# Expert weights of a two-layer MoE trunk: fixed transfers for all 32 experts, GpSimd gathers for overflow, next stage's weights issued behind them

## The chip, the cores and the metric

The kernel runs on one core of a Trainium2 chip. The metric is device time in microseconds, the median of several executions. Before the change it was 1186.57 us (three runs, 1174.49 to 1190.48). One further execution was profiled; every row below comes from it.

## What is computed

Two layers work on 544 tokens (512 prompt, 32 sample) of width 1024, all in float32. Layer 0 has a gated linear attention and pooling mixer, layer 1 a latent attention and gMLP mixer. Each mixer is followed by a mixture of experts: per token one group out of four, then the top two of the group's eight experts.

```python
def hier_moe(h, wg, bg, we, be, w1, w3, w2):
    ...
    g_sel = jnp.argmax(g_logits, axis=-1)
    top_v, top_i = lax.top_k(e_logits, TOP_K)
    gate = jax.nn.softmax(top_v, axis=-1) * g_prob[:, None]
    eid = g_sel[:, None] * EXPERTS_PER_GROUP + top_i
    y = grouped_experts(x, eid, gate, w1, w3, w2)
...
    hid = jax.nn.silu(xb @ w1[e]) * (xb @ w3[e])
    y = (hid @ w2[e])
...
hp = layernorm(ALPHA * hp + hier_moe(hp, *mw), ln_ffn_g[layer], ln_ffn_b[layer])
```

An expert has three matrices of 1 MB (w1 and w3 of 1024x256, w2 of 256x1024). A layer thus reads 96 MB of expert weights. On these inputs the reference's routing gives no expert of layer 0 more than 62 rows; in layer 1 expert 19 gets 78 and expert 22 gets 69.

## The kernel before

The kernel is a sequence of stages, each a block in which every engine has its own program: the even mixer with the experts of layer 0, the odd mixer with the experts of layer 1, and a last combination with its layer norm (`combine_last`). Between blocks the engines meet at a barrier.

**Experts by pairs.** Each expert has 64 slots for rows; experts are worked two at a time, so pair b is experts 2b and 2b+1 on 128 partitions. Pairs 0 to 15 are the 32 experts. Rows beyond 64 of an expert go to overflow blocks, which form pairs 16 and up: none in layer 0, one (pair 16, two blocks, 14 and 5 rows) in layer 1. `PEELED` is 15: pairs 0 to 14 are written out, and a loop of run-time length runs from pair 15 to `end`, which the routing computes into `meta` (semaphore `d_meta`).

**TensorE, per pair:** the up-products (L1894, w1 and w3, counted by `h_ps`), the transposes of the next pair's rows (L1887, `xT_ps`) and of the hidden rows (L1900), the down-products (L1907, w2, counted by `y_ps`). VectorE copies the result out (L1989, `y_sb`).

**SyncE (SP), the weights.** w1 and w3 go into four slots (`first`, `SLOT13` = 4; `load13`, four transfers of 1 MB), w2 into two (`second`, `SLOT2` = 2; `load2`, two of 1 MB). For b = 4 to 14 SP waits for `h_ps` of pair b-4 and issues `load13(b)`, then for `y_ps` of pair b-4 and issues `load2(b-2)`; after that `load2(13)` and `load2(14)`. Then it waits for `d_meta` and runs the loop from pair 15, where it reads the experts' numbers and the counts to wait for from `meta` and `need` into registers, and issues `load13` and `load2` with register addresses.

**GpSimd (POOL), the rows.** Per pair one gather of the rows of a coming pair (L1846) and one scatter of the result (L1852), each an indirect DMA with one index per partition; an index above the bound moves no row. In the loop from pair 15 it copies the index column first, and at the end of each turn waits until gather and scatter have landed. The block ends when its last scatter has landed.

**The odd mixer** combines the experts of layer 0 with its own norm. SP issues `y_rows` of tile 0, w of column group 0, tile 1, w of groups 1 and 2 (three parts, 1664, 2048 and 2048 KB), then `ffn_g`, `ffn_b`; ScalarE's queue issues `ffn_gT` and `ffn_bT` (4 KB each, 4 bytes a piece) first. VectorE sums and normalises tile 0, TensorE turns it (L1235) between two runs of idle products that keep it busy (L209), ScalarE scales it by `ffn_gT`, `ffn_bT` (L970, `turned_z`), TensorE multiplies it by w (L1208, `project`).

**`combine_last`** issues `y_rows` of tile 0, then the norm's `ffn_g` and `ffn_b` (512 KB each), then tiles 1 to 4.

Of the kernel before, what the change touches and what calls it, by code (L numbers as in the profile page):

```python
# [13 lines left out]
P = 128  # L14
# [40 lines left out]
def constant_table():  # L55
# [13 lines left out]
    put(c, "pairs", np.tile(np.arange(OVER // 2)[None, :] * 2.0, (P, 1)))  # L69
    put(c, "fills", np.tile(np.arange(9)[None, :] * SLOTS, (P, 1)))  # L70
# [22 lines left out]
    groups = {"all": ["ident"], "route": ["tri_strict", "tri_incl", "ones", "iota", "valid", "assignment0", "assignment1", "fills", "pairs"],  # L93
# [757 lines left out]

def odd_mixer(nc, S, W):
# [3 lines left out]
    FIRST, FW = [0, AW, AW + MW], [AW, MW, MW]  # L856
    KPOS = [0, 128, 256, 384, SEQ + PAST]
    if True:
        front, late, back = (Span(nc, "m1_", MAP["first"] + i * W13, MAP["first"] + (i + 2) * W13) for i in (0, 2, 4))
# [8 lines left out]
        with Stage(nc, "m1w_") as wc, ExitStack() as inner:  # L868
            w = [front(f"w{c}", [P, KT, FW[c]]) for c in range(3)]
            xT = front("xT", [P, KT, TOK])  # L870
            w_in = [wc.sem(f"w_in{c}") for c in range(3)]
# [3 lines left out]
            ws = front("ws", [P, 4, P])  # L875
# [47 lines left out]
            def _(sp):  # L923
                win = D["w_in_odd"][0].rearrange("(k p) n -> p k n", p=P)

# [6 lines left out]
                def load_w(c):  # L932
                    sp.dma_start(w[c], win[:, :, FIRST[c]:FIRST[c] + FW[c]]).then_inc(w_in[c], 16)
# [22 lines left out]
            def _(act):  # L956
# [616 lines left out]
def moe(nc, S, W):  # L1573
# [4 lines left out]
    if True:  # L1578
        sb = rest(nc, L, INDEX)
        meta = sb("meta", [1, 64], I32)  # L1580
        need = sb("need", [1, 64], I32)
# [3 lines left out]
        scur = sb("e_scur", [P, 1], I32)  # L1585
        xg = rest(nc, L, 0)("e_xg", [P, 2, DM])
# [4 lines left out]
        if True:  # L1591
# [23 lines left out]
            row, tmp1 = kept("r_row", [1, OVER]), kept("r_tmp1", [1, OVER])  # L1615
# [8 lines left out]
            BASE_PS, BEND_PS, OVER_PS, MORE_PS = bank[6][:, 256:256 + NE], bank[6][0:NE, 300:301], bank[6][0:1, 320:320 + OVER], bank[6][0:SLOTS, 384:384 + OVER]  # L1624
# [53 lines left out]
            def vector(dve):  # L1678
                V = nc.vector

                def link(ins):
                    dve.wait_ge(dch.sem, dch.inc(ins))
# [107 lines left out]
                link(V.tensor_scalar(tmp1, row, float(NE), None, ALU.is_lt))  # L1790
# [14 lines left out]
        if True:  # L1805
# [13 lines left out]
            def sync(sp):  # L1819
# [400 lines left out]
```

## Time and profile before

| | us |
|---|---|
| median of three runs | 1186.57 |
| lowest, highest | 1174.49, 1190.48 |
| the profiled execution | 1182.24 |
| its span, first to last instruction | 1180.4 |
| TensorE busy in the span | 1028.3 (87%) |
| VectorE, ScalarE, GpSimd busy | 386.9, 218.9, 120.7 |
| moved by DMA | 276.70 MB, mean 234 GB/s |

Spans are read off four views: the page's 40 slices of 29.5 us, the waits by engine, the timeline of single instructions, and the windows, which give each engine's busy time in a stretch. In the timeline a row is: start, duration, engine, line, operation, output<-inputs, shape, count, and in brackets the idle time before it with what ended it. The experts of layer 0 run from 294 to 533 us, those of layer 1 from 874 to 1136.

### The profile page before, as it was taken

What the parts mean: (1) busy time and instruction counts of PE and PEld (TensorE: products, weight loads), DVE (VectorE), ACT (ScalarE), POOL (GpSimd) and SP (SyncE); (2) the same over time, 40 slices, a digit from 0 to 9 for tenths busy, and PEclk for the clock granted to TensorE, in tenths of its full rate; (3) what the DMA queues carried; (4) which work ended last, traced back from release to release, by engine and by line L of the source; (5) the groups of instructions that cost most, each with busy time, mean ns of one, the idle gap of its engine ahead of it and who ended that gap; (6) DMA issues with size and microseconds to landing.
All of it is one profiled execution on the core that took longest, in us unless ns stands there. A gap on an engine that the chain in (4) does not pass through costs nothing. (4 is left out here: it accounts for less than half of the span.)

```text
span 1180.4 us, 11907 instructions
## 1 busy us (share of the span) xinstructions
PE 1028.3 (87%) x4504; PEld 514.9 (44%) x4504; DVE 386.9 (33%) x1141; ACT 218.9 (19%) x523; POOL 120.7 (10%) x102
## 2 busy tenths in 40 slices
PE   6999999998998878896999879999889977888777
PEld 4444555457343223345555446554654322323322
DVE  0022225756111111125266454564731111111117
ACT  2222112021211111010333532121111111001100
POOL 0000000001111111113143220000011111111100
PEclk9999899997999899898999979999879989989988
DMA  9600007058799999857600029100859999997743
GB/s 329 263 2 1 1 1 296 1 187 353 311 417 420 419 421 420 332 237 266 213 10 3 4 73 352 66 19 19 330 196 418 419 420 420 421 412 305 291 158 154
DMA packets 66455, 276.70 MB, mean 234 GB/s; under 512 B 18930, under 2 KB 22995, under 8 KB 39968
## 3 DMA queue, kind: packets, MB, share of 16 engines
q1 hardware_dynamic: 50528, 252.99, 53.3%
q0 software_dynamic: 9856, 17.91, 4.1%
q10 hardware_dynamic: 6016, 5.06, 1.5%
q8 instruction: 35, 0.57, 0.2%
q14 instruction: 20, 0.16, 0.0%
HBM read 269.02 MB, written 24.72 MB: 249 GB/s over the span
## 5 line engine op out<-in xcount | busy, mean ns | idle before, releaser
L1894 PE MATMUL bank<-first,l_e_xT 128*64 128x512 f32 x1056 | 234.4, 596 | 7.9 <-DMA first<-in_expert_w 7.9
L1907 PE MATMUL bank<-second,l_e_hidT 128*64 128x512 f32 x528 | 144.6, 698 | 57.0 <-DMA second<-in_expert_w 53.5
L1894 PEld LDWEIGHTS bank<-first,l_e_xT 128*64 128x64 f32 x1056 | 81.0, 138 | 154.8 <-issue 154.7
L712 PE MATMUL bank<-m_w,m_xT 128*128 128x512 f32 x256 | 115.1, 605 | 1.5 <-ACT m_xp L522 1.5
L1989 DVE COPY l_e_y<-bank 128x512 f32<-128x512 f32 x66 | 45.7, 692 | 176.1 <-PE bank L1907 176.1
L1907 PEld LDWEIGHTS bank<-second,l_e_hidT 128*64 128x64 f32 x528 | 43.8, 159 | 134.4 <-issue 77.5
L1980 DVE TENSOR_TENSOR l_e_hid<-l_e_sil,bank 128x256 f32<-128x256 f32 x33 | 13.9, 421 | 227.5 <-ACT l_e_sil L1957 227.5
L1208 PE MATMUL bank<-m_w,m_xT 128*128 128x512 f32 (+1 forms) x192 | 80.9, 576 | 7.8 <-ACT m_xT L970 7.8
L1957 ACT ACTIVATE l_e_sil<-bank 128x256 f32<-128x256 f32 x33 | 12.7, 385 | 388.9 <-PE bank L1894 388.9
L712 PEld LDWEIGHTS bank<-m_w,m_xT 128*128 128x128 f32 x256 | 48.5, 194 | 59.6 <-issue 57.8
L1408 PE MATMUL bank<-m1a_wo,m1a_catP 128*128 128x512 f32 x128 | 60.1, 613 | 0.0
L350 PE MATMUL bank<-m_wo,m_xT 128*128 128x512 f32 x128 | 58.3, 609 | 1.0 <-ACT m_xT L566 0.8
L1208 PEld LDWEIGHTS bank<-m_w,m_xT 128*128 128x128 f32 x192 | 36.6, 194 | 46.2 <-issue 37.0
L1953 ACT ACTIVATE l_e_xT<-bank 128x512 f32<-128x512 f32 x70 | 41.6, 597 | 54.9 <-PE bank L1887 54.9
L1852 POOL DMA_INDIRECT y_rows<-l_e_y,l_sidx x30 | 29.8, 994 | 213.7 <-DVE l_e_y L1989 213.7
L1887 PEld LDWEIGHTS bank<-ident,l_e_xg 128*128 128x128 f32 x280 | 36.9, 195 | 29.0 <-issue 26.0
L1846 POOL DMA_INDIRECT l_e_xg<-x_rows,l_gidx x28 | 28.3, 1010 | 195.8 <-PE bank L1887 195.8
L1887 PE MATMUL bank<-ident,l_e_xg 128*128 128x128 f32 x280 | 46.0, 288 | 1.9 <-DMA l_e_xg<-x_rows,l_gidx 1.9
L350 PEld LDWEIGHTS bank<-m_wo,m_xT 128*128 128x128 f32 x128 | 24.3, 195 | 30.0 <-issue 28.3
L1388 PE MATMUL bank<-m_val,m1a_pT 128*128 128x64 f32 (+1 forms) x192 | 28.2, 274 | 8.0 <-DVE m1a_att L1531 5.1
L1484 ACT ACTIVATE m1a_pr<-bank,m1a_nb 128x128 f32<-128x128 f32 (+4 forms) x40 | 19.9, 498 | 78.5 <-DVE m1a_nb L1510 78.5
L1408 PEld LDWEIGHTS bank<-m1a_wo,m1a_catP 128*128 128x128 f32 x128 | 23.7, 196 | 24.2 <-issue 24.0
(338 smaller groups left out, 1114.4 us busy)
## 6 DMA issues: line engine op xcount, KB each, us to landing
first<-in_expert_w SPq DMA_DIRECT2D x132, 1024.0 KB, 19.3
second<-in_expert_w SPq DMA_DIRECT2D x66, 1024.0 KB, 21.7
m_w<-in_w_in_even SPq DMA_DIRECT2D x4, 2048.0 KB, 19.4
m_wo<-in_w_out_even SPq DMA_DIRECT2D x1, 4096.0 KB, 27.9
x_rows<-x_tok SPq DMA_DIRECT2D x8, 512.0 KB, 3.5
m_w<-in_w_in_odd SPq DMA_DIRECT2D x2, 2048.0 KB, 21.8
m1a_wo<-in_w_out_odd SPq DMA_DIRECT2D x1, 4096.0 KB, 12.8
c_y<-y_rows SPq DMA_DIRECT2D x4, 1024.0 KB, 9.9
```

What stands on the lines that cost most here:

```text
L350: mm = T.matmul(bank[0:n, :], catT[:, k, 0:n], wo[:, k, h * HALF:(h + 1) * HALF], start=(k == 4), stop=(k == 3))
L712: mm = T.matmul(bank[c % 2][0:n, :], xT[:, k, t * P:t * P + n], w[c][:, k, :], start=(k == 0), stop=(k == KT - 1))
L1208: mm = T.matmul(bank[i % 2][0:n, 0:FW[c]], xT[:, k, t * P:t * P + n], w[c][:, k, :], start=(k == 0), stop=(k == KT - 1))
L1388: mm = T.matmul(bank[5][0:n, h * MV:(h + 1) * MV], pT[0:rows, i % 4, b, 0:n], val[0:rows, slot, h * MV:(h + 1) * MV], start=(h == 0 and b ...
L1408: mm = T.matmul(bank[6 + h][0:n, :], catP[:, k, 0:n], wo[:, k, h * HALF:(h + 1) * HALF], start=(k == 4), stop=(k == 3))
L1846: nc.gpsimd.indirect_dma_start(out=xg[:, j, :], out_offset=None, in_=S.x_rows, in_offset=bass.IndirectOffsetOnAxis(ap=index.bitcast(U32), ...
L1852: nc.gpsimd.indirect_dma_start(out=S.y_rows, out_offset=bass.IndirectOffsetOnAxis(ap=index.bitcast(U32), axis=0), in_=ysb[:, j, :], in_off ...
L1887: mm = T.transpose(X_PS[k // 4][:, (k % 4) * P:(k % 4 + 1) * P], xg[:, j, k:DM:KT], ident)
L1894: mm = T.matmul(UP_PS[SLOTS * c:SLOTS * (c + 1), :], xT[:, k, SLOTS * c:SLOTS * (c + 1)], W.w13(pair, c)[:, :, k, :], start=(k == 0), stop ...
L1907: mm = T.matmul(Y_PS[h][SLOTS * c:SLOTS * (c + 1), :], hidT[:, f, SLOTS * c:SLOTS * (c + 1)], W.w2(pair, c)[:, f, h * HALF:(h + 1) * HALF] ...
L1953: A.activation(xT[:, 4 * h:4 * h + 4, :].rearrange("p k n -> p (k n)"), X_PS[h][:], ACT.Copy).then_inc(xT_sb, 1)
L1989: V.tensor_copy(ysb[:, j, h * HALF:(h + 1) * HALF], Y_PS[h][:]).then_inc(y_sb, 1)
```

## The change

- SP's written-out loop goes to pair 15 instead of 14, so that pair 15 has fixed addresses and its `load13` stands right behind `load2(12)`; SP's run-time loop, its registers and the table `need` are gone.
- Behind `load2(15)`, SP waits for `h_ps` of pair 13 and calls `after`: in layer 0 `OddAhead.load` (ffn_gT, ffn_bT and the three parts of the odd mixer's w), in layer 1 `LastAhead.load` (the last norm's ffn_g and ffn_b). The places of these in SBUF are weight slots 0 and 1. The stages after no longer load them.
- The routing computes `widx`, for each overflow block the 128 row numbers of its expert's weights (a row is 8 KB of w1, w3 or w2); a block without an expert gets numbers above the bound.
- In GpSimd's loop, each turn b has, besides the row gather and scatter, four gathers of w1 and w3 for pair b+1 once `h_ps` of pair b is there, and two of w2 once `y_ps` of pair b is there. At the end of the turn it waits for gather, scatter and weights and signals `ready13` and `ready2`. For pair 15 itself it signals them when SP's transfers have landed. TensorE's loop waits for `ready13` and `ready2`.

```diff
 def sync(sp):
-    for b in range(SLOT13, PEELED):
+    for b in range(SLOT13, PAIRS):
         sp.wait_ge(h_ps, b - SLOT13 + 1)
         W.load13(sp, b)
         sp.wait_ge(y_ps, b - SLOT13 + 1)
         W.load2(sp, b - SLOT13 + SLOT2)
-    for b in range(PEELED - SLOT13 + SLOT2, PEELED):
+    for b in range(PAIRS - SLOT13 + SLOT2, PAIRS):
         sp.wait_ge(y_ps, b - SLOT2 + 1)
         W.load2(sp, b)
-    sp.wait_ge(d_meta, 1)
-    end = sp.value_load(meta[0:1, MAXB:MAXB + 1], ...)
-    with sp.Fori(PEELED, end, 1) as b:
...
-        sp.wait_ge(h_ps, up_done)
-        W.load13(sp, PEELED, e)
-        sp.wait_ge(y_ps, down_done)
-        W.load2(sp, PEELED, e)
+    sp.wait_ge(h_ps, PAIRS - 2)
+    after(sp)

 # gpsimd, written-out pairs
+            if b == PEELED - 1:
+                pool.wait_ge(W.in13[PEELED % SLOT13], 64 * (PEELED // SLOT13 + 1))
+                pool.sem_inc(ready13, 1)
             pool.wait_ge(y_sb, 2 * b + 2)
             scatter(b % 2, sidx[:, b:b + 1])
+        pool.wait_ge(W.in2[PEELED % SLOT2], 32 * (PEELED // SLOT2 + 1))
+        pool.sem_inc(ready2, 1)
 # gpsimd, loop
         with pool.Fori(PEELED, end, 1) as b:
             pool.wait_ge(xT_ps, b * 2 + 2)
             nc.gpsimd.tensor_copy(gcur[:], gidx[:, bass.ds(b + 1, 1)]).then_inc(g_cp, 1)
+            nc.gpsimd.tensor_copy(wcur, widx[:, bass.ds(b * 2 - 2 * PEELED, 2)]).then_inc(g_cp, 1)
...
+            gather(1, gcur)
+            pool.wait_ge(h_ps, b + 1)
+            pool.sem_inc(going, 1)
+            for c in range(2):
+                for i, name in enumerate(("expert_w1", "expert_w3")):
+                    weights(S.slot13[PEELED % SLOT13][:, c, i * KT * DE:(i + 1) * KT * DE], name, wcur[:, c:c + 1], more13)
...
+            scatter(1, scur)
+            pool.wait_ge(y_ps, b + 1)
+            pool.sem_inc(going, 1)
+            for c in range(2):
+                weights(S.slot2[PEELED % SLOT2][:, c, :], "expert_w2", wcur[:, c:c + 1], more2)
             pool.wait_ge(xg_in[1], b * 16 - 16 * (PAIRS // 2 - 2))
             pool.wait_ge(y_out[1], b * 16 - 16 * (PAIRS // 2 - 1))
+            pool.wait_ge(more13, (b + (1 - PEELED)) * 64)
+            pool.sem_inc(ready13, 1)
+            pool.wait_ge(more2, (b + (1 - PEELED)) * 32)
+            pool.sem_inc(ready2, 1)

 # tensor, loop
-            pe.wait_ge(W.in13[PEELED % SLOT13], (b + (PEELED // SLOT13 + 1 - PEELED)) * 64)
+            pe.wait_ge(ready13, b + (1 - PEELED))
...
-            pe.wait_ge(W.in2[PEELED % SLOT2], (b + (PEELED // SLOT2 + 1 - PEELED)) * 32)
+            pe.wait_ge(ready2, b + (1 - PEELED))

+class OddAhead:
...
+    def load(self, sp):
+        D = self.S.d
+        sp.dma_start(self.fgT, ...).then_inc(self.lnT_in, 16)
+        sp.dma_start(self.fbT, ...).then_inc(self.lnT_in, 16)
+        win = D["w_in_odd"][0].rearrange("(k p) n -> p k n", p=P)
+        for c in range(3):
+            sp.dma_start(self.w[c], win[:, :, self.first[c]:self.first[c] + self.width[c]]).then_inc(self.w_in[c], 16)

 # odd mixer, sync
                 load_y(0)
-                load_w(0)
                 load_y(1)
-                load_w(1)
-                load_w(2)
 # odd mixer, scalar
-                act.dma_start(fgT[:], ...).then_inc(lnT_w, 16)
-                act.dma_start(fbT[:], ...).then_inc(lnT_w, 16)
 # combine_last, sync
                 sp.dma_start(yin[0:n, t, :, :], S.y_pairs[t * P:t * P + n, :, :]).then_inc(y_in[t], 16)
-                if t == 0:
-                    sp.dma_start(g[:], ...).then_inc(ln_w, 16)
-                    sp.dma_start(b[:], ...).then_inc(ln_w, 16)
```

## Rows read from the trace of the kernel before

**Rows 1.** Page, 40 slices of 29.5 us: rate of all DMA.

```profile
GB/s 329 263 2 1 1 1 296 1 187 353 311 417 420 419 421 420 332 237 266 213 10 3 4 73 352 66 19 19 330 196 418 419 420 420 421 412 305 291 158 154
```

**Rows 2.** Waits of TensorE: total us, times, longest.

```profile
PE bank L1907 <- DMA second<-in_expert_w: 53.5, 18, 5.2
```

**Rows 3.** Timeline: pairs 11 to 15 of layer 0, then 13 and 16 of layer 1.

```profile
467.16 0.38 ACT L1957 ACTIVATE l_e_sil<-bank 128x256 f32<-128x256 f32 x1 [11.66 <-PE bank L1894]
...
489.29 5.35 PE L1907 MATMUL bank<-second,l_e_hidT 128*64 128x512 f32 x16 [2.48 <-DMA second<-in_expert_w]
...
503.51 3.65 PE L1907 MATMUL bank<-second,l_e_hidT 128*64 128x512 f32 x16 [0.23 <-issue]
...
526.59 0.38 ACT L1957 ACTIVATE l_e_sil<-bank 128x256 f32<-128x256 f32 x1 [10.15 <-PE bank L1894]
...
532.24 0.69 DVE L1989 COPY l_e_y<-bank 128x512 f32<-128x512 f32 x1 [0.96 <-PE bank L1907]
...
1084.52 3.65 PE L1907 MATMUL bank<-second,l_e_hidT 128*64 128x512 f32 x16 [0.23 <-issue]
...
1121.12 8.81 PE L1894 MATMUL bank<-first,l_e_xT 128*64 128x512 f32 x32 [7.90 <-DMA first<-in_expert_w]
```

**Rows 4.** Timeline of SP: last loads of layer 0, overflow load of layer 1.

```profile
499.27 1.85 SPq L198 DMA_DIRECT2D first<-in_expert_w  x4
507.20 0.81 SPq L203 DMA_DIRECT2D second<-in_expert_w  x2
...
1107.75 2.03 SPq L198 DMA_DIRECT2D first<-in_expert_w  x4
```

**Rows 5.** Tile `second`: landing of pair 13's w2, layer 0 (477.5:480), layer 1 (1055:1060).

```profile
L203 SPq DMA_DIRECT2D second<-in_expert_w x2: 328/875/1422, 478.2 to 478.6; - x2
...
DMA to landing us min/median/max: 11.3/13.8/16.3
...
L203 SPq DMA_DIRECT2D second<-in_expert_w x2: 328/380/432, 1056.8 to 1057.1; - x2
...
DMA to landing us min/median/max: 12.0/15.4/18.9
```

**Rows 6.** Windows: PE, PEld, DVE, ACT, POOL busy (count), granted clock, DMA share, GB/s.

```profile
490.00:495.00 5.00, 5.00 (x18) 1.42 (x17) 1.01 (x2) 0.00 (x0) 0.00 (x0) 0.68 0.32 129
```

**Rows 7.** Timeline of GpSimd: second of two gathers in a row, then the end of layer 0.

```profile
286.31 1.01 POOL L1637 DMA_INDIRECT l_e_xg<-x_rows,l_gidx  x1 [0.30 <-issue]
...
522.69 1.06 POOL L1846 DMA_INDIRECT l_e_xg<-x_rows,l_e_gcur  x1 [0.83 <-POOL l_e_gcur L1870]
...
533.73 1.00 POOL L1852 DMA_INDIRECT y_rows<-l_e_y,l_e_scur  x1 [9.78 <-DVE l_e_y L1989]
```

**Rows 8.** DMA view: indirect issues of GpSimd, with median us to landing.

```profile
y_rows<-l_e_y,l_sidx POOLq DMA_INDIRECT x30, 8.3
...
l_e_xg<-x_rows,l_e_gcur POOLq DMA_INDIRECT x3, 2.2
y_rows<-l_e_y,l_e_scur POOLq DMA_INDIRECT x3, 2.7
```

**Rows 9.** Timeline: start of the odd mixer.

```profile
538.41 0.33 SPq L930 DMA_DIRECT2D m_val<-y_rows  x1
...
550.57 1.09 PE L1235 MATMUL bank<-ident,x_tok 128*128 128x128 f32 x8
...
551.50 2.40 PE L209 MATMUL bank<-ident 128*128 128x128 f32 x20
...
555.38 0.46 ACT L970 ACTIVATE m_xT<-bank,m_ffn_bT,m_ffn_gT 128x128 f32<-128x128 f32 x1 [26.43 <-DMA m_ffn_bT<-in_ln_ffn_b]
...
558.34 7.37 PE L1208 MATMUL bank<-m_w,m_xT 128*128 128x416 f32 x16 [4.45 <-ACT m_xT L970]
...
580.60 5.75 PE L1208 MATMUL bank<-m_w,m_xT 128*128 128x416 f32 x16
```

**Rows 10.** Timeline of TensorE in the last combination: tile 0.

```profile
1145.91 3.67 PE L2045 MATMUL bank<-c_y,c_weight 128*128 128x512 f32 x8 [1.05 <-DMA c_y<-y_rows]
```

More of the change, by code:

```diff
@@ L69, in constant_table @@
     put(c, "pairs", np.tile(np.arange(OVER // 2)[None, :] * 2.0, (P, 1)))
+    for layer in range(DEPTH):
+        put(c, f"row{layer}", (layer * NE * P + i[:, None]) * 1.0)
     put(c, "fills", np.tile(np.arange(9)[None, :] * SLOTS, (P, 1)))
@@ L91, in constant_table @@
     put(c, "sin", np.sin(ang).reshape(P, NT * 16))
-    groups = {"all": ["ident"], "route": ["tri_strict", "tri_incl", "ones", "iota", "valid", "assignment0", "assignment1", "fills", "pairs"],
+    groups = {"all": ["ident"], "route": ["tri_strict", "tri_incl", "ones", "iota", "valid", "assignment0", "assignment1", "fills", "pairs", "row0", "row1"],
               "rope": ["cos", "sin", "upto"]}
@@ L855, in odd_mixer @@
     KEYS = SEQ + PAST + DEC
-    FIRST, FW = [0, AW, AW + MW], [AW, MW, MW]
+    FW = S.odd.width
     KPOS = [0, 128, 256, 384, SEQ + PAST]
     if True:
-        front, late, back = (Span(nc, "m1_", MAP["first"] + i * W13, MAP["first"] + (i + 2) * W13) for i in (0, 2, 4))
+        late, back = (Span(nc, "m1_", MAP["first"] + i * W13, MAP["first"] + (i + 2) * W13) for i in (2, 4))
         sb = late
@@ L1585, in moe @@
         scur = sb("e_scur", [P, 1], I32)
+        wcur = sb("e_wcur", [P, 2], I32)
         xg = rest(nc, L, 0)("e_xg", [P, 2, DM])
@@ L1789, in vector @@
                 link(V.tensor_copy(row, OVER_PS))
-                link(V.tensor_scalar(tmp1, row, float(NE), None, ALU.is_lt))
+                V.tensor_scalar(widx[:, 0:OVER], row, float(P), C(f"row{layer}"), ALU.mult, ALU.add)
+                link(V.tensor_scalar(tmp1, row[0:1, :], float(NE), None, ALU.is_lt))
                 link(V.reduce_sum(nb1[0:1, :], tmp1, AX.X))
@@ L2011, in combine_last @@
     with Stage(nc, f"c{layer}_") as cc:
-        cb, cs = Span(nc, f"c{layer}_", MAP["first"], MAP["first"] + 2 * W13), cc.sem
+        cb, cs = S.last.span, cc.sem
         yin = cb("y", [P, NT, 2, DM])
@@ L2169, in stream_step @@
         S.y_rows = nc.dram_tensor("y_rows", [2 * TOK, DM], F32, kind="Internal").ap()
+        S.odd, S.last = OddAhead(nc, ctx, S), LastAhead(nc, ctx, S)
         S.y_pairs = S.y_rows.rearrange("(t k) c -> t k c", k=2)
@@ L2172, in stream_step @@
         with Weights(nc, S, 0) as W:
-            layer_block(nc, W, even_mixer(nc, S, W), *moe(nc, S, W))
+            layer_block(nc, W, even_mixer(nc, S, W), *moe(nc, S, W, S.odd.load))
         with Weights(nc, S, 1) as W:
-            layer_block(nc, W, odd_mixer(nc, S, W), *moe(nc, S, W))
+            layer_block(nc, W, odd_mixer(nc, S, W), *moe(nc, S, W, S.last.load))
         combine_last(nc, S, 1)
```

88 lines of the change are left out of this document (47 added, 41 removed).

## The prediction

> **What bounds the kernel now.** I read the page's slices first, then the waits of TensorE, then the timeline where those waits stand. In the slices the experts' stretches are the ones near 420 GB/s, slices 11 to 15 and 30 to 35 (counted from 0); between them the DMA is nearly idle [rows 1]. The waits agree: TensorE loses 53.5 us to w2 that is late, in 18 waits of at most 5.2 [rows 2]. So the middle of each expert stretch hangs on DMA rate. The question for this change is whether its three edits touch that middle. They do not: they touch the last pairs of a layer, the seam to the next stage, and the one overflow pair. At the last pairs the picture is another. In layer 0 pair 12's down-products still wait 2.48 us for w2, pair 13's start without a DMA wait [rows 3], and the DMA rate has meanwhile fallen to 129 GB/s [rows 6]. From pair 13 on TensorE sets the pace. In layer 1 pair 13 likewise starts unhindered; the overflow pair 16 then waits 7.90 us for its w1 and w3 [rows 3].
>
> The sum below is made against the profiled execution, 1182.24 us (span 1180.4), which is 0.4% under the median of 1186.57.
>
> **1. Pair 15 with fixed addresses: a loss.** Today `load13(15)` goes out at 499.27 [rows 4], though pair 11's up-products, which free its slot, were done by 467.16 [rows 3]. Yet pair 15 never waits for it. Moving it up 32 us therefore gains nothing by itself; but SP's queue now carries these 4.19 MB ahead of `load2(13)`. Today pair 13's w2, issued at 478.2 and 478.6, lands up to 16.3 us later, at about 494.7; TensorE is ready at 503.51 - 0.23 = 503.3 [rows 3, 5]. At 420 GB/s [rows 1] the 4.19 MB add 10.0 us: landing at 504.7, a stall of 1.4. The slices' rate is a mean of all DMA engines; at 490 to 495 a share of 0.32 of them was still working while the rest were done [rows 6], so the last landing lags the mean, and I let the addition be 10 to 12 us: stall 1.4 to 3.4, taken 2.4. In layer 1 the issues are at 1056.8 and 1057.1, the landing up to 18.9 later, 1076.0, plus 10 to 12; TensorE is ready at 1084.3 [rows 3, 5]: stall 1.8 to 3.8, taken 2.8. A stall has a second price: after 2.48 us of waiting the down-products took 5.35 us instead of 3.65, 1.7 more, and the granted clock of that stretch is 0.68, a mix of 1.2 and 2.4 GHz [rows 3, 6]. I add 1.7 once, for the longer stall. Sum: 2.4 + 2.8 + 1.7 = **+6.9**. Lower bound 0, if today's slack of 8 us at pair 13 covers it; upper 3.4 + 3.8 + 2 x 1.7 = 10.6.
>
> **2. GpSimd's loop: a loss at each layer's end.** The loop's last turn issues six weight gathers even when there is nothing to fetch. A gather occupies GpSimd 1.0 to 1.06 us, and the one trace of two in a row has 0.30 idle between them [rows 7]: 1.37 from start to start. The four for w1 and w3 wait for pair 15's up-products, which ScalarE sees at 526.59 [rows 3]; from a start at about 527.3 (0.8 for the wait, as between copy and gather in [rows 7]) they run 5.5 us to 532.8, and the index copy behind them with its wait takes some 1.0 more, to 533.8. The scatter queued behind them starts today at 533.73 [rows 7], since VectorE's last copy ends at 532.9 [rows 3]. So these four lie under the pair's down-products, all but 0.1 us. The two for w2 stand behind the scatter: the second starts 1.3 + 1.37 after it and lands 2.2 later (an empty gather), where today the block ends with the scatter's landing after 2.7 [rows 8]. That is 1.3 + 1.37 + 2.2 - 2.7 + 0.1 = 2.3 per layer, **+4.6** in all. Lower bound 1.9 per layer, with gathers 1.06 apart. Upper: no row of the trace gathers rows of 8 KB. Against a price by bytes speaks that the gather for pair 16 of layer 0, which is empty, takes 1.06 us, the full one at 286.31 takes 1.01 [rows 7]; for it, only that the row is twice as long. So I double the spacing to 2.74: four gathers take 11.0 and push the scatter by 5.6, the w2 gather costs 1.37 more: 9.2 per layer. I take 2.3, the end that the empty gather is nearest to. The new waits on GpSimd ahead of pair 15 hold back only the scatter of pair 14: it would wait for pair 15's w1 and w3, which by step 1 land two pairs before TensorE needs them, and nobody waits for that scatter before pair 16.
>
> **3. The overflow pair: a small loss.** Layer 1 really needs both halves (two experts, 14 and 5 rows): 4.19 MB then 2.10 MB. Today SP issues at 1107.75 and TensorE starts at 1121.12 after waiting 7.90 [rows 3, 4]. GpSimd wakes 0.8 later and its first gather takes 1.06 before data flow, some 1.1 us behind SP's; the following ones, 1.37 apart, are ahead of 1 MB per 2.5 us. Then `ready13` is not sent when w1 and w3 land: it stands behind the scatter of pair 15, the two w2 gathers and the scatter's landing in the same queue, behind 4.19 MB. I add 1.1 for that: **+2.2**. Bounds 0 and 6 (the scatter's landing of 8.3 beside traffic against 2.7 without [rows 8] gives 5.6). w2 is needed only 11 us after w1, so it stays covered.
>
> Here a rule speaks against the change. The overflow load today shows 4.19 MB in place 13.4 us after issue [rows 3, 4]. The Trainium skill, page "DMA: Bandwidth & Descriptors", section "Bandwidth", measures 341 GB/s for a transfer of 1 MB issued from GpSimd and 425 for 16 MB. By the first figure four gathers would take, an estimate, 12.3 us instead of 10.0, and the sum would be 10.3 instead of 8.0; no row here shows it. I keep the rate of the rows, since four gathers are queued one behind the other.
>
> **4. The seam to the odd mixer: the gain.** There ScalarE waits until 555.38 for `ffn_bT`, whose load shares the DMA with w; tile 0 is turned by 550.57 + 1.09 = 551.7 [rows 9]. With the prefetch ScalarE starts at 551.75: 3.6 us. TensorE's gap of 4.45 us before the first projection [rows 9] closes with it, and the projection takes 5.75, as for tile 1, instead of 7.37: 1.6 more. Sum **-5.2**. Tile 0 arriving earlier gives nothing, because the products that keep TensorE busy run until then anyway. The two further waits on the way, w of groups 1 and 2, were not waited for. Bounds: -6.5 (tile 1's own load, freed of w) and 0 (rival C).
>
> **5. The last combination.** Without the norm's 1 MB between them, TensorE's wait of 1.05 us for tile 0 [rows 10] shrinks; the tile still shares with the next one. **-0.5**, bounds -1.05 and 0.
>
> **At nothing:** the routing's edit (some instructions on one partition less, one of 128x18 more) lies under pair 0's up-products; without that cover it would be worth well under 1 us, either way. The copy of `wcur` is under pair 15's up-products. SP's run-time loop held nobody up.
>
> **Sum:** 6.9 + 4.6 + 2.2 - 5.2 - 0.5 = +8.0; 1182.24 + 8.0 = **1190.2 us**.
>
> **The rivals.**
>
> A, the forecast, no measurable change with a small loss, 1190.2: chance 0.45.
>
> B, the order costs nothing: pair 13's slack holds since its w2 is not truly last in line. For it, today's landing is 8 us ahead of need; against it, 4.19 MB are 10 us. 1190.2 - 6.9 = 1183.3: 0.28.
>
> C, the prefetch is still under way at layer 0's end: `load2(15)` goes out at 507.20 [rows 4], or 2 to 4 us later with a stall; 2.1 and 5.9 MB behind it take 19 us at 420 GB/s, up to about 530, and the slow engines lag some 5 more, to the last scatter at 533.73. Then the scatter lands after 8.3 instead of 2.7 [rows 8], +5.6, and part or all of the 5.2 goes: 1195.8 to 1201. 0.12.
>
> D, on the other side, slower: the price of a weight gather grows with its row. With spacing g a layer's end costs max(0, 4g - 5.4) + g + 0.9. At 2.74 it is 9.2, the kernel 1190.2 + 2 x 6.9 = 1204.0. It decides, over 2% (23.6 us), where the ends cost 10.1 each, from g = 2.9 us. For it, nothing in the trace prices an 8 KB row; against it, the empty gather's 1.06. 0.12, a bit over half of it beyond that point.
>
> E, faster by over 2%: all losses at their lower bounds and all gains at their upper give 3.8 - 7.6, -4 us; nothing in the rows carries 24. 0.03, for what I have not seen.
>
> **Range and chances.** A to C span 1178 (lower bounds) to 1201. The executions before spread from 1174.49 to 1190.48, so I take 1176 to 1204. About 2% is what a measurement of this kernel can tell from no change. Faster 0.03, same 0.89 (A, B, C, the lower part of D), slower 0.08.
>
> **What would show it.** Step 1: a DMA wait of 1 to 4 us before pair 13's down-products in both layers (L1907's), none before 14 and 15; none at 13 makes B right. Step 2: in layer 0, two GpSimd gathers behind the last scatter and the odd mixer's first instruction 7 to 9 us after VectorE's last copy, today 538.4 - 532.9 = 5.5 [rows 3, 9]; spacing near 1.4, not 2.7. Step 3: a wait before pair 16's up-products of 9 to 11 us instead of 7.90. Step 4: no gap between L209 and the first L1208, which takes 5.7. What would make it wrong: a stall at pairs 14 or 15, a prefetch landing after 536, or SP held so long by a full queue that w2 goes out late.

## The result

The changed kernel takes 1192.68 us (median; 1185.34 to 1200.56) against 1184.11 us for the kernel before on the same chip: ratio 1.0078, 95% interval 1.0058 to 1.0098. That is +9.2 us (6.9 to 11.6), a small loss, within 2% of no change, and where the sum put it (+8.0). The profiled execution took 1188.73 us, its span is 1187.0 (before 1180.4), the mean granted clock 0.925 (0.934).

The total hides that steps of the sum were off and cancelled. Nor can the two profiles be compared by their absolute times: layer 0's first up-products start at 284.9 us here and at 294.2 in the kernel before, and two kernels below that share all code ahead of them with the kernel before have 284.4 and 290.5. So distances inside a stretch are compared. The change first shows on TensorE at the end of layer 0 (timeline of the changed kernel, TensorE; L1947 are the down-products, L1927 the transposes of the next pair's rows, L1233 is the odd mixer's first projection):

```profile
496.04 3.65 PE L1947 MATMUL bank<-second,l_e_hidT 128*64 128x512 f32 x16 [0.91 <-DMA second<-in_expert_w]
...
521.25 0.82 PE L1927 MATMUL bank<-ident,l_e_xg 128*128 128x128 f32 x5 [2.15 <-DMA l_e_xg<-x_rows,l_e_gcur]
...
522.87 3.65 PE L1947 MATMUL bank<-second,l_e_hidT 128*64 128x512 f32 x16 [0.23 <-issue]
...
550.60 5.85 PE L1233 MATMUL bank<-m_w,m_xT 128*128 128x416 f32 x16 [0.76 <-ACT m_xT L995]
```

Pair 13's down-products now wait for w2 (in [rows 3] they did not). The transposes of pair 16's rows wait 2.15 us for a row gather, a wait that the kernel before did not have and the prediction did not name. The projection starts 16.0 us after its stage's first instruction (534.58; before 538.41, so 19.9), and takes 5.85 instead of 7.37 [rows 9].

The same in layer 1, with the overflow pair and the last combination (L1934 up-products, L2082 combination):

```profile
1065.33 5.35 PE L1947 MATMUL bank<-second,l_e_hidT 128*64 128x512 f32 x16 [3.41 <-DMA second<-in_expert_w]
...
1082.08 5.35 PE L1947 MATMUL bank<-second,l_e_hidT 128*64 128x512 f32 x16 [2.75 <-DMA second<-in_expert_w]
...
1108.82 3.65 PE L1947 MATMUL bank<-second,l_e_hidT 128*64 128x512 f32 x16 [0.23 <-issue]
1122.56 9.57 PE L1934 MATMUL bank<-first,l_e_xT 128*64 128x512 f32 x32 [10.09 <-POOLq L1918]
...
1150.62 5.80 PE L2082 MATMUL bank<-c_y,c_weight 128*128 128x512 f32 x8 [1.11 <-DMA c_y<-y_rows]
```

Pair 13 waits 2.75 us and its products then take 5.35 instead of 3.65 us. The overflow pair waits 10.09 instead of 7.90 and starts 13.74 us behind pair 15's down-products. In the kernel before that distance was 11.56, from this row to the start at 1121.12 [rows 3]:

```profile
1109.56 3.65 PE L1907 MATMUL bank<-second,l_e_hidT 128*64 128x512 f32 x16 [0.23 <-issue]
```

The first product of y takes 5.80 instead of 3.67 [rows 10].

GpSimd at the end of layer 0 (timeline; L1867 row gather, L1861 weight gathers, L1873 scatter):

```profile
515.33 1.05 POOL L1867 DMA_INDIRECT l_e_xg<-x_rows,l_e_gcur  x1 [0.82 <-POOL l_e_wcur L1897]
519.95 1.01 POOL L1861 DMA_INDIRECT first<-in_expert_w,l_e_wcur  x1 [3.57 <-PE bank L1934]
521.26 1.00 POOL L1861 DMA_INDIRECT first<-in_expert_w,l_e_wcur  x1 [0.30 <-issue]
...
528.09 1.03 POOL L1873 DMA_INDIRECT y_rows<-l_e_y,l_e_scur  x1 [3.04 <-DVE l_e_y L2029]
529.42 1.02 POOL L1861 DMA_INDIRECT second<-in_expert_w,l_e_wcur  x1 [0.31 <-issue]
530.74 1.00 POOL L1861 DMA_INDIRECT second<-in_expert_w,l_e_wcur  x1 [0.31 <-issue]
```

The gathers stand 1.31 apart. The scatter is out as soon as y is there, so the four gathers ahead of it cost nothing; the two behind it do. VectorE's rows show the length of that tail, as the idle time between its last copy of y and its first instruction of the next stage: 7.53 us, before 5.69. (The expectations below count to the first instruction on any engine, some 0.2 us less.)

```profile
526.56 0.69 DVE L2029 COPY l_e_y<-bank 128x512 f32<-128x512 f32 x1 [0.95 <-PE bank L1947]
534.79 0.54 DVE L1102 MEMSET m_kst<- 128x576 f32 x1 [7.53 <-PEq L158]
```

The kernel before:

```profile
538.62 0.54 DVE L1077 MEMSET m_kst<- 128x576 f32 x1 [5.69 <-PEq L156]
```

The total of one kernel spreads by 6 to 17 us from run to run; most of these landmarks (a wait, or the distance of two instructions) come back within a few tenths, as the first experiment shows. So the experiments are read by landmarks, and the totals only where a kernel was timed several times.

### The profile page after: what moved, and what is told of

It is laid out like the page before. It is cut to its first block and busy times, and to the rows that moved or that the text cites. A ratio compares the mean times of both kernels' runs of the same rounds, so it can differ in the third digit from the quotient of the medians.

```text
span 1187.0 us, 11839 instructions
## 1 busy us (share of the span) xinstructions
PE 1029.4 (87%) x4504; PEld 514.7 (43%) x4504; DVE 386.5 (33%) x1133; ACT 218.7 (18%) x523; POOL 139.3 (12%) x123
## 5 line engine op out<-in xcount | busy, mean ns | idle before, releaser
L1934 PE MATMUL bank<-first,l_e_xT 128*64 128x512 f32 x1056 | 235.1, 597 | 10.1 <-POOLq L1918 10.1
L1947 PE MATMUL bank<-second,l_e_hidT 128*64 128x512 f32 x528 | 147.9, 712 | 60.0 <-DMA second<-in_expert_w 56.9
L1934 PEld LDWEIGHTS bank<-first,l_e_xT 128*64 128x64 f32 x1056 | 80.6, 138 | 158.4 <-issue 158.4
L714 PE MATMUL bank<-m_w,m_xT 128*128 128x512 f32 x256 | 112.7, 595 | 1.5 <-ACT m_xp L524 1.5
L1947 PEld LDWEIGHTS bank<-second,l_e_hidT 128*64 128x64 f32 x528 | 44.0, 160 | 140.2 <-issue 79.5
L1997 ACT ACTIVATE l_e_sil<-bank 128x256 f32<-128x256 f32 x33 | 12.7, 384 | 398.1 <-PE bank L1934 398.1
L1233 PE MATMUL bank<-m_w,m_xT 128*128 128x512 f32 (+1 forms) x192 | 79.4, 567 | 4.1 <-ACT m_xT L995 4.1
L1433 PE MATMUL bank<-m1a_wo,m1a_catP 128*128 128x512 f32 x128 | 63.0, 638 | 0.0
L1873 POOL DMA_INDIRECT y_rows<-l_e_y,l_sidx x30 | 30.1, 1003 | 219.8 <-DVE l_e_y L2029 219.8
L1233 PEld LDWEIGHTS bank<-m_w,m_xT 128*128 128x128 f32 x192 | 35.8, 190 | 41.8 <-issue 36.2
L1867 POOL DMA_INDIRECT l_e_xg<-x_rows,l_gidx x28 | 28.3, 1010 | 196.3 <-PE bank L1927 196.3
L1927 PEld LDWEIGHTS bank<-ident,l_e_xg 128*128 128x128 f32 x280 | 36.8, 195 | 29.0 <-issue 24.3
L1927 PE MATMUL bank<-ident,l_e_xg 128*128 128x128 f32 x280 | 45.7, 287 | 2.2 <-DMA l_e_xg<-x_rows,l_e_gcur 2.2
L1663 POOL DMA_INDIRECT l_e_xg<-x_rows,l_gidx x4 | 4.1, 1026 | 290.5 <-DMA x_rows<-x_tok 183.9
```

The costliest lines, as they stand in the source:

```text
L714: mm = T.matmul(bank[c % 2][0:n, :], xT[:, k, t * P:t * P + n], w[c][:, k, :], start=(k == 0), stop=(k == KT - 1))
L1233: mm = T.matmul(bank[i % 2][0:n, 0:FW[c]], xT[:, k, t * P:t * P + n], w[c][:, k, :], start=(k == 0), stop=(k == KT - 1))
L1433: mm = T.matmul(bank[6 + h][0:n, :], catP[:, k, 0:n], wo[:, k, h * HALF:(h + 1) * HALF], start=(k == 4), stop=(k == 3))
L1867: nc.gpsimd.indirect_dma_start(out=xg[:, j, :], out_offset=None, in_=S.x_rows, in_offset=bass.IndirectOffsetOnAxis(ap=index.bitcast(U32), ...
L1873: nc.gpsimd.indirect_dma_start(out=S.y_rows, out_offset=bass.IndirectOffsetOnAxis(ap=index.bitcast(U32), axis=0), in_=ysb[:, j, :], in_off ...
L1927: mm = T.transpose(X_PS[k // 4][:, (k % 4) * P:(k % 4 + 1) * P], xg[:, j, k:DM:KT], ident)
```

## Experiments

**The changed kernel a second time,** unaltered, to see which differences between the two profiles are the change's at all.

> The changed kernel, unaltered, for a second profile. Theory RUN VARIATION (what the two profiles differ by in work that the change does not touch is not the change): waits at down(13) of 0.9 and 2.75 us, the wait of 2.15 us for pair 16's rows, tails of 7.3 and 7.2 us, the seam and up(16) 13.7 us behind down(15) come back within 0.3 us each, while the first up projection of layer 0 lies anywhere from 284 to 295 and the two slow wo products of the odd mixer (5.35 and 6.42 us) may come or not. Rival SYSTEMATIC: both wo products are slow by the same again, and the 4.1 us belong to the change.

Measured: the landmarks come back: 1.08 and 2.92 us at pair 13, 2.44 at pair 16's rows, tails of 7.55 and 7.24. The overflow pair does not keep to 0.3: it starts 15.0 us behind pair 15. What moves freely is untouched work: the first up-products at 290.4 instead of 284.9, the two wo products at 3.65 and 4.94 us instead of 5.35 and 6.42. And the first product of y, in the first profile (first line), and in this one:

```profile
1145.76 3.75 PE L2082 MATMUL bank<-x_tok,ident 128*128 128x512 f32 x4 [7.95 <-PEq L158]
...
1150.67 3.34 PE L2082 MATMUL bank<-x_tok,ident 128*128 128x512 f32 x4 [7.96 <-PEq L158]
1155.55 3.67 PE L2082 MATMUL bank<-c_y,c_weight 128*128 128x512 f32 x8 [1.53 <-DMA c_y<-y_rows]
```

Behind the same 8 us of idle time it takes 3.67 here and 5.80 in the first profile. The windows (of the first profile, then of this one; the third number from the end is the granted clock) give 0.51, the level of 1.2 GHz, in the 5 us with the slow product, and 1.00, that of 2.4 GHz, in those with the fast one:

```profile
1150.00:1155.00 5.00, 4.38 (x6) 1.87 (x7) 0.00 (x0) 0.00 (x0) 0.00 (x0) 0.51 1.02 433
...
1155.00:1160.00 5.00, 4.45 (x11) 2.09 (x12) 0.74 (x2) 0.00 (x0) 0.00 (x0) 1.00 1.01 428
```

So without any change of the kernel the clock moves this product by 2 us, and the odd mixer, from its stage's start to layer 1's first up-products, takes 334.0 us in one profile and 329.6 in the other. Whether the change makes the slow product more likely stays open. Leaving out the profiles with additional idle products below, it took 5.37 to 5.80 us in five of the six with weight gathers, behind 8 us of idle time, and 5.31 in one of the four without them, behind 5.5 us.

**The order of the fixed loads.**

Pair 15's loads go back behind `load2(14)`; their addresses stay fixed.

```
-                for b in range(SLOT13, PAIRS):
+                for b in range(SLOT13, PEELED):
 ...
+                sp.wait_ge(h_ps, PEELED - SLOT13 + 1)
+                W.load13(sp, PEELED)
+                sp.wait_ge(y_ps, PEELED - SLOT2 + 1)
+                W.load2(sp, PEELED)
```

> Only change against the changed kernel: the fixed loads of pair 15 go back to where the kernel before had them, load13(15) behind load2(14). Theory ORDER (load13(15), issued ahead of load2(13), makes pair 13's down projection late): PE's wait on DMA second at down(13), 0.91 us in layer 0 and 2.75 us in layer 1 of the changed kernel, is gone, and the down(13) that took 5.35 us in layer 1 takes 3.7 again; layer 0 gains about 1 to 2 us, layer 1 about 4.5 us, together 5.5 to 6.5 us. Rival PREFETCH (the wait came from the additional 2.6 MB in flight or from other memory traffic, not from the order): the waits at down(13) stay within 0.5 us of the changed kernel's, and the time stays within 2 us. Neither says anything of the overflow pair: the tails behind the last copy stay near 7.3 us in both layers.

Measured, 1187.12 us against 1183.06, ratio 1.0060 (1.0028 to 1.0092). Timeline of TensorE, pair 13 of layer 0, then pairs 12, 13 and 15 of layer 1:

```profile
498.13 3.65 PE L1951 MATMUL bank<-second,l_e_hidT 128*64 128x512 f32 x16 [0.23 <-issue]
...
1068.21 5.35 PE L1951 MATMUL bank<-second,l_e_hidT 128*64 128x512 f32 x16 [3.40 <-DMA second<-in_expert_w]
...
1082.43 3.65 PE L1951 MATMUL bank<-second,l_e_hidT 128*64 128x512 f32 x16 [0.23 <-issue]
...
1107.47 3.65 PE L1951 MATMUL bank<-second,l_e_hidT 128*64 128x512 f32 x16 [0.23 <-issue]
```

Both waits are gone and the slow product with them. From pair 12's down-products to pair 15's, layer 1 takes 39.3 us instead of 43.5; in layer 0 from pair 12's to pair 13's 15.5 instead of 16.2. So against this profile the order costs 0.7 us in layer 0 and 4.2 in layer 1, 4.9 together (5.5 to 6.5 expected), and the rival that blames the prefetch falls. Pair 12's product of 6.6 us in layer 0 stays, so that one does not come from the order. By the two ratios the total is only 2 us less than the changed kernel's; the intervals do not tell 2 from 5. Here 0.6 us went to pair 16's rows (2.72) and 0.8 to the overflow pair (14.5).

**The weight gathers that fetch nothing.** Layer 0's six calls and the waits for them left out (shown is the first of the two loops).

```
 ...
-                    for c in range(2):
+                    for c in range(2 if layer else 0):
 ...
```

> Left out: the six weight gathers of layer 0, and the waits for them. In layer 0 they fetch nothing with these inputs (no overflow pair there). Theory POOL TAIL: the stretch from the last copy of y to the first instruction of the odd mixer falls from 7.33 us to about 5.5 us, as in the kernel before; layer 1 stays as in the changed kernel. For the wait of 2.15 us for pair 16's rows in layer 0: theory PREFETCH TRAFFIC says it stays at 1.5 to 2.5 us, since that gather is issued ahead of the weight gathers; rival GPSIMD'S QUEUE says it falls below 0.5 us. Rival to POOL TAIL: the tail is set by the scatter's landing, and stays above 7 us.

```profile
525.81 0.82 PE L1929 MATMUL bank<-ident,l_e_xg 128*128 128x128 f32 x5 [2.16 <-DMA l_e_xg<-x_rows,l_e_gcur]
...
537.64 0.54 DVE L1102 MEMSET m_kst<- 128x576 f32 x1 [5.83 <-PEq L158]
```

The tail falls from 7.53 to 5.83: the calls behind the scatter cost 1.7 us. The wait for pair 16's rows is unmoved, 2.16: it is not GpSimd's queue. (Time of the one run: 1190.61.)

**Without the prefetch.** The changed kernel with w, `fgT` and `fbT` loaded in the odd mixer, as before.

```
-            layer_block(nc, W, even_mixer(nc, S, W), *moe(nc, S, W, S.odd.load))
+            layer_block(nc, W, even_mixer(nc, S, W), *moe(nc, S, W, lambda sp: None))
 ...
```

> The changed kernel without its prefetch of the odd mixer's weights: w, fgT and fbT are loaded in the odd mixer as before; order, weight gathers and combine's prefetch stay. Theory SUM OF PARTS: the seam's gain of 5.4 us goes, PE's wait of 2.15 us for pair 16's rows in layer 0 goes (the gather lands in 2 to 3 us), the tail behind layer 0's last copy stays 7.3 us; against the changed kernel +3 us, against before +12 us. Rival SEAM WORTH NOTHING: within 1 us of the changed kernel. Rival GPSIMD'S QUEUE for the wait for pair 16's rows: it stays at 1.5 us or more without prefetch traffic.

Measured 1197.68 against 1183.86, ratio 1.0138 (1.0082 to 1.0194). DMA view of 496 to 540 us, issue to landing of pair 16's row gather, in the changed kernel and here; then the first projection here:

```profile
l_e_xg<-x_rows,l_e_gcur POOLq DMA_INDIRECT x1, 5.9
...
l_e_xg<-x_rows,l_e_gcur POOLq DMA_INDIRECT x1, 2.1
...
557.27 8.14 PE L1243 MATMUL bank<-m_w,m_xT 128*128 128x416 f32 x16 [4.42 <-ACT m_xT L1005]
```

The gather lands in 2.1 us instead of 5.9, and nobody waits for it. The projection starts 20.1 us behind its stage again, behind a gap of 4.42 us, and takes 8.14. The tail stays 7.55. So the prefetch gives 5.4 us at the seam against the kernel before, 6.3 against this profile, and takes 2.2 back at pair 16. By the two ratios the changed kernel would lose 7 us without it, by the landmarks 3.2 to 4.1; the two intervals overlap.

**The prefetch alone**, put into the kernel before: pair 15 and the overflow pair stay register-addressed loads of SP, no weight gathers.

```
                     W.load2(sp, PEELED, e)
+                sp.wait_ge(h_ps, PAIRS - 2)
+                after(sp)
 ...
```

> The kernel before with one part of the change alone: the next stage's weights fetched behind the last expert loads; pair 15 and the overflow pairs stay loads of SyncE by expert number. Theory SUM OF PARTS: the seam into the odd mixer is 5.4 us shorter, the gather of pair 16's rows in layer 0 collides with the prefetch and PE waits about 2 us for it (0 before), the tail behind the last copy is 5.5 us in layer 0 and 4.75 in layer 1 as before, combine's first products take about 3.7 us; against before -3 to -5 us. Rival SEAM IS GIVEN BACK (the odd mixer waits for something else next, so that an earlier start is lost by the end of its projections): the end of the projections moves by under 2 us and the time is within 1 us of before. Rival THE POOL GATHERS DELAY THE ROW GATHER: PE's wait for pair 16's rows in layer 0 is under 0.5 us, since no weight gather is on GpSimd.

Measured 1175.02 us against 1183.06, ratio 0.9955 (0.9928 to 0.9982): faster than before by 5.3 us (2.1 to 8.5; the medians lie 8 us apart). Rows of TensorE and VectorE at layer 0's end, and the time from the last scatter's issue to its landing:

```profile
520.28 0.82 PE L1912 MATMUL bank<-ident,l_e_xg 128*128 128x128 f32 x5 [2.04 <-DMA l_e_xg<-x_rows,l_e_gcur]
...
532.72 0.54 DVE L1100 MEMSET m_kst<- 128x576 f32 x1 [6.43 <-PEq L156]
...
548.45 5.85 PE L1231 MATMUL bank<-m_w,m_xT 128*128 128x416 f32 x16 [0.77 <-ACT m_xT L993]
...
y_rows<-l_e_y,l_e_scur POOLq DMA_INDIRECT x1, 3.4
```

The wait for pair 16's rows is there without a single weight gather, 2.04 us; pair 13 does not wait; the overflow pair starts 11.5 us behind pair 15; the projection starts 15.9 us behind its stage (532.52). Layer 0's tail is 6.43, not the 5.69 of before: the scatter lands 3.4 us after its issue instead of 2.7.

**The row gather earlier.** In addition GpSimd issues the gather of pair b+2's rows where it issued that of pair b+1.

```
+                    if b == PEELED - 1:
+                        pool.wait_ge(xT_ps, 2 * b + 4)
+                        gather(1, gidx[:, b + 2:b + 3])
 ...
```

> As the kernel with the prefetch alone, and GpSimd's gather of a pair's rows is issued one turn earlier in the overflow turns (pair 16's rows behind the transposes of pair 15, ahead of the scatter of pair 14). Theory SUM OF PARTS: PE's wait of about 2 us for pair 16's rows in layer 0 goes, since the gather is issued some 8 to 10 us earlier, and all else is as with the prefetch alone: against before -5 to -7 us. Rival PREFETCH TRAFFIC MOVES THE WAIT (the gather meets load13(15) or load2(14) instead and delays these): PE waits for DMA second or DMA first instead, and the time is that of the prefetch alone.

Measured 1179.26 us, ratio 0.9968 (0.9943 to 0.9994), 3.8 us under before (0.7 to 6.7), where 5 to 7 was expected; the total does not tell it from the prefetch alone. The wait for pair 16's rows is gone: VectorE's last copy ends 1.6 us earlier, at 524.66. The next stage begins at 532.40, as with the prefetch alone (532.52):

```profile
523.97 0.69 DVE L2017 COPY l_e_y<-bank 128x512 f32<-128x512 f32 x1 [0.96 <-PE bank L1935]
532.61 0.54 DVE L1100 MEMSET m_kst<- 128x576 f32 x1 [7.94 <-PEq L156]
```

The tail has grown to 7.94, and what grew in it is the scatter's landing. DMA view of 496 to 540 us (rate in 40 slices of 1.1 us; then the time from the last scatter's issue to its landing), and SP's second transposed load:

```profile
GB/s 447 402 447 425 425 425 328 346 421 428 432 425 263 34 8 138 377 369 389 405 397 395 395 385 385 385 391 367 378 395 229 0 7 0 186 462 395 432 384 354
...
y_rows<-l_e_y,l_e_scur POOLq DMA_INDIRECT x1, 5.0
...
500.42 7.15 SPq L867 DMA_DIRECT2D m_ffn_bT<-in_ln_ffn_b  x1
```

The prefetch moves data until slice 29 (counted from 0); w's last part lands at 530.0. The scatter issued at 525.5 lands at 530.5; with the prefetch alone it was issued at 527.1 and landed at 530.5 too. The gain on TensorE was given back, and the end of the traffic is the candidate; the next experiment moves it. The rival named a wait on TensorE; the wait is in the landing instead. The rate also has a hole in slices 12 to 15, 509 to 514 us. There the two transposed loads of 4 bytes a piece, queued ahead of w, land (511.4 and 512.9), and SP had stood 7.15 us at the issue of the second. The changed kernel has the hole as well: 177, 17 and 64 GB/s at 507 to 510, with SP held 1.37 us at `fbT` and 5.94 at the first part of w.

**w ahead of the transposed loads.**

```
-        sp.dma_start(self.fgT, ...
-        sp.dma_start(self.fbT, ...
         for c in range(3):
             sp.dma_start(self.w[c], ...
+        sp.dma_start(self.fgT, ...
+        sp.dma_start(self.fbT, ...
```

> As the kernel with prefetch and the earlier gather of rows, and SyncE issues the three loads of the odd mixer's w ahead of the two transposed loads fgT and fbT. Theory TRAFFIC SETS THE STAGE'S END (with the earlier gather, the last scatter of layer 0 took 5.0 us to land instead of 3.4 and the next stage began at the same 532.4, since the prefetch was in flight until 529.7; the two transposed loads leave a hole of about 3 us in the DMA rate at 510 to 513): the hole goes, w has landed by about 526.5, the scatter lands in 2.7 to 3.5 us, and the stretch from the last copy of y to the odd mixer's first instruction falls from 7.7 to 5.5 to 6.5 us; against before -5.5 to -7 us. Rival THE SCATTER IS SLOW BY ITSELF (or by the two transposed loads, which now run beside it): it lands in 5 us or more, the stretch stays at 7.5 us or more, and the time stays at -4 us against before.

```profile
GB/s 432 343 395 417 402 447 432 424 410 395 328 447 402 458 395 408 397 384 363 373 381 389 415 380 387 384 391 387 387 347 156 199 53 0 7 0 156 439 432 417
...
y_rows<-l_e_y,l_e_scur POOLq DMA_INDIRECT x1, 3.7
```

The hole is gone, the scatter lands in 3.7 us (2.7 to 3.5 expected), and the tail is 6.64 on VectorE, 6.43 to the stage's first instruction, where 5.5 to 6.5 was expected. So the traffic set the stage's end. The transposed loads are now last and land at 531.0 and 532.3, the scatter at 532.7. (Everything lies 3.6 us later in this run. Issued at 511.1, w's last part lands at 531.6, 3.4 us behind the last copy; with w behind the transposed loads it was 530.0, 5.3 behind.) Measured 1175.81, ratio 0.9937 (0.9910 to 0.9965): 7.5 us under before. The interval overlaps those of the two variants above, so what the new order adds shows in the tail and not in the total.

**The scatter ahead of the overflow's signal.** `ready13` sent before the wait for the scatter.

```
-                    pool.wait_ge(y_out[1], b * 16 - 16 * (PAIRS // 2 - 1))
                     pool.wait_ge(more13, (b + (1 - PEELED)) * 64)
                     pool.sem_inc(ready13, 1)
+                    pool.wait_ge(y_out[1], b * 16 - 16 * (PAIRS // 2 - 1))
```

> The changed kernel, and GpSimd signals ready13 before it waits for the scatter of the pair, instead of after. In layer 1 the last of the four gathers landed at about 1121.7 and the scatter at 1122.3. Theory START OF THE GATHER (the overflow pair's weights come late since GpSimd issues its four calls 1.31 us apart behind a wait for pair 15's up projection): PE's up(16) starts 0.3 to 0.8 us earlier, 13.0 to 13.5 us behind down(15)'s start instead of 13.74 (11.56 before). Rival THE SCATTER'S WAIT IS THE TERM: up(16) starts 2 us earlier, 11.5 to 12 us behind down(15)'s start.

```profile
1105.71 3.65 PE L1947 MATMUL bank<-second,l_e_hidT 128*64 128x512 f32 x16 [0.23 <-issue]
1119.17 9.51 PE L1934 MATMUL bank<-first,l_e_xT 128*64 128x512 f32 x32 [9.81 <-POOLq L1917]
```

13.46 us instead of 13.74, the shortest of eight profiles with weight gathers (to 15.1), at the edge of what the first theory gave and far from the 11.5 to 12 of the rival. Here the last gather, issued at 1108.48, landed up to 10.5 later, 1119.0, and TensorE started at 1119.17; the scatter, landing at 1119.6, would have held it. So the scatter is worth some 0.4 us here (0.6 in the changed kernel's first profile, where the last gather landed at 1121.7 and the scatter at 1122.3), and the gathers the rest.

**The last combination.** Two doses of idle products on TensorE at its start, in two kernels: 40 calls ahead of tile 0's residual product, or 3 calls behind it (six short products; the filler below). The edit of the second:

```
             residual_part(0)
+            keep_busy(T, bank[7], ident, 3)
             for t in range(NT):
```

> The changed kernel, and TensorE runs 40 more transposes of the identity into an unused bank at the start of the last combine, while it waits for y. Theory COLD CLOCK (the first product of y takes 5.80 us instead of 3.67 since the engine was idle 8.0 us before the block and 1.1 us before the product): it takes 3.6 to 4.3 us, and combine's start-to-end falls by 1.5 to 2 us from 41.3. Rival LATE Y (the y rows land later behind the weight gathers): the product keeps 5.8 us or starts later, and the stretch stays within 0.5 us.

> The changed kernel, and TensorE runs three transposes' worth of idle work (6 short products into an unused bank, about 1.3 us at the lower clock) between the residual product of tile 0 and the first product of y, where it stood idle 1.1 us. Theory CLOCK GAP (the granted clock is low at the start of combine in every version; it rose 4.0 to 4.1 us behind the first product in the kernel before and two variants, 4.7 us with 80 products without a gap, and only 8.1 to 9.2 us in the others, which idle 1.1 us in between): the clock rises 4 to 5 us behind the first product, the first product of y takes 3.6 to 4.0 us instead of 5.80, and combine from its first product to the end takes 39.3 to 39.9 us instead of 41.3. Rival LENGTH OF THE IDLE TIME AHEAD (8 us behind the weight gathers against 5.5 in the kernel before): the clock rises at 8 us or later, and the product keeps 5.3 us or more.

The large dose was a miss: its products took 11.42 us, y's first product ran in 3.60 but started 13.0 us behind the block's first, where it had been 4.9; 1210.41 us. The small one (1189.34 us):

```profile
1153.19 1.49 PE L211 MATMUL bank<-ident 128*128 128x128 f32 x6
1154.58 3.90 PE L2082 MATMUL bank<-c_y,c_weight 128*128 128x512 f32 x8
```

That fits the clock. From its first product to the end the combination took 38.0 us, where 39.3 to 39.9 was expected. It does not prove the filler's use, since the unaltered kernel's second profile had 3.67 without it.

**Everything that gained, together:** prefetch alone, earlier row gather, w first, small filler.

> The variant with prefetch alone, earlier gather of rows and w ahead of the transposed loads, plus the same filler in combine. Theory SUM OF PARTS: layer 0's tail 6.4 us, no wait for pair 16's rows, the first product of y at 3.6 to 4.0 us; against before -6 to -9 us. Rival NOTHING LEFT: not measurably below the variant without filler (ratio 0.9937).

Measured 1173.03 us, ratio 0.9893 (0.9851 to 0.9934): 12.7 us (7.8 to 17.6) under the kernel before. Its tail in layer 0 is 6.37, y's first product 3.67. The median is the lowest of all kernels measured, but the interval overlaps that of the variant without the filler, so what the filler adds is not shown; the gain over the kernel before is.

## Why the prediction came out right

The total was right, the sum partly by luck: layer 0's stall came out 1.7 us smaller against the order undone, and a wait of 2.2 us that the sum did not have came in.

| step | predicted | landmarks | from |
|---|---|---|---|
| 1 order, layer 0 | +2.4 | +0.7; against before +2.0 (to +3.7 in seven profiles) | order undone; pair 12 to pair 14 |
| 1 order, layer 1, with clock | +2.8 + 1.7 | +4.2 | order undone |
| 2 two tails | +4.6 | +1.8 and +2.4 | VectorE's idle time; 1.7 with the calls left out |
| 3 overflow pair | +2.2 | +2.2 (first profile; +1.9 to +3.5 in eight) | distance from pair 15 |
| 4 seam | -5.2 | -5.4 | both profiles |
| 5 combination | -0.5 | not told | clock: 3.67 or 5.80 |
| not named: pair 16's rows | 0 | +2.2 | prefetch taken away |
| sum | +8.0 | +8.1 (+9.4 with 2.0 in the first row) | measured +9.2 (6.9 to 11.6) |

**Step 1** had the mechanism and both layers' order of size; the term mis-sized against this profile is layer 0's stall. The prediction set a later landing against a TensorE that is ready at a fixed time, with pair 12's down-products at 5.35 us. In the changed kernel's profile they took 6.64, which used up most of the stall. The other profiles with this order bear that out; pair 12 and 13 of layer 0 in the one with the small filler, whose code is the same up to there:

```profile
479.85 5.01 PE L1947 MATMUL bank<-second,l_e_hidT 128*64 128x512 f32 x16 [4.07 <-DMA second<-in_expert_w]
...
496.02 5.35 PE L1947 MATMUL bank<-second,l_e_hidT 128*64 128x512 f32 x16 [2.51 <-DMA second<-in_expert_w]
```

Pair 12 is 1.6 us shorter there and pair 13 waits 1.6 longer: the landing is what stays. The distance shows it best. In all seven profiles with this order pair 13's down-products start 16.2 us behind pair 12's, in the kernel before 14.2 [rows 3]: 2.0 us later, where the sum had 2.4. What a later landing costs TensorE depends on how long pair 12 takes, and that moved between the profiles. Over the seven the stall (0.91, 0.93, 0.94, 0.96, 1.08, 2.51, 3.88) goes with pair 12's clock; at the 5.35 us of before it would be 0.91 + 1.29 = 2.2, near the 2.4 of the sum. In layer 1 it is 2.75 to 2.92 in all seven, where 2.8 was predicted. In the five new kernels with the old order no pair 13 waits, so rival B fell: the waits come with the order and go with it.

**Step 2** held closely. The tail of layer 1, before and then in the changed kernel:

```profile
1141.13 2.05 DVE L2080 TENSOR_SCALAR c_weight<-ident,gates 128x128 f32<-128x128 f32 x10 [4.80 <-PEq L156]
...
1145.77 2.05 DVE L2117 TENSOR_SCALAR c_weight<-ident,gates 128x128 f32<-128x128 f32 x10 [7.24 <-PEq L158]
```

Spacing was 1.31 where 1.37 was taken, and it was 1.31 (1107.68, 1108.99, 1110.30, 1111.59) where the rows of 8 KB are really fetched, so rival D, a price by the size of the row, falls.

**Step 3** held in size, by another split. The prediction gave 1.1 us to the start and 1.1 to the signal. The signal is worth 0.4 to 0.6. The rest is the gathers: the first is issued 1.14 us ahead of pair 15's down-products, SP's load of before 1.81 ahead [rows 3, 4], and the last 1.31 x 3 later. The rate is lower too. Windows of 2 us from 1111 to 1121 give 377, 332, 414, 406 and 377 GB/s, mean 381; the same windows of before 438, 418, 434, 399 and 410, mean 420. The Trainium skill, "DMA: Bandwidth & Descriptors", section "Bandwidth", gives 341 GB/s for 1 MB from GpSimd and 425 for 16 MB. The four queued calls with the two of w2 behind them lie between, at 381.

**Step 4** held in both parts: 3.9 us of waiting and 1.5 in the first projection.

**Step 5** was not wrong in a way that the runs can show. With the prefetch alone the combination took 38.6 us from its first product to the end, before 39.3; with the weight gathers 41.2 and 39.9 in the two profiles of one kernel. The clock of one product is larger than the term. Without additional idle products the six profiles with weight gathers average 41.1 us, the four without them 39.4. So a loss of 1 to 2 us here, which neither the prediction nor the table has, is possible and not shown.

**What was missed** is the price of the prefetch to its neighbours. Rival C looked for it at the last scatter alone, and gave it 0.12. In the changed kernel the traffic was done by then: the rate is 390 and 380 GB/s at 515 to 525 and 115 at 525 to 530, and the scatter landed in 2.7 as before. But the same traffic meets the gather of pair 16's rows, issued at 515.3 and needed at 519.1, which lands after 5.9 us instead of 2.2 [rows 8]. Nobody needs these rows; layer 0 has no pair 16, and the loop gathers one pair beyond the last. The Trainium skill, "DMA: Bandwidth & Descriptors", section "SWDGE vs HWDGE vs iDMA", says that GpSimd's transfers and the others feed different queues of each DMA engine, which takes turns. The trace agrees that the gather does not queue behind the whole prefetch: issued at 515.3, it landed at 521.2, while the last part of w, issued at 509.6, took 17.8 us, to 527.4. Rival C came true in part as soon as the row gather was moved out of the way: then the scatter took 5.0 us, not the 8.3 that it named.

## What to carry to other kernels

A change with several edits can come out even because gains and losses cancel: here the prefetch is worth about half a per cent, and the two others more than eat it, so the edit to keep was found by running one part alone and by taking single parts out. Moving a transfer ahead in a queue can cost what stands behind it (here 0.7 to 2.0 and 4.2 us), even where the moved one has no reader for a long time. And a prefetch into idle DMA time has to be checked against every small transfer that runs in that time, the gathers for work that does not exist among them; when one is moved out of the way, look which one is next.

## What was not expected of the hardware

- A gather or scatter of GpSimd beside a stream of loads at 380 to 390 GB/s landed after 5.0 to 6.1 us instead of 2.1 to 2.7 without, though it moves little or nothing (an empty gather: 2.1 and 5.9).
- With two loads of 4 KB in pieces of 4 bytes ahead of three large ones in SP's queue, SP stood 7.15 us at the second, and the rate fell to 34 and 8 GB/s in slices of 1.1 us about the time when they landed. Put behind the large ones they left no hole.
- Between two profiles of one kernel, the granted clock in the same 5 us behind the same 8 us of idle time was 0.51 and 1.00, and the product that lay there took 5.80 and 3.67 us.
